# Modulation scale and shift as columns, two weight blocks read early, and small loads re-queued in a one-core decoder block

## The chip, the cores and the metric

The kernel runs on one NeuronCore of a Trainium2 chip. The metric is the device time of one execution in microseconds, lower is better. Engine names are those of the profile: PE is TensorE (PEld its weight loads), DVE is VectorE, ACT is ScalarE, POOL is GpSimd, SP is SyncE, which here only issues transfers. "SPq" is SP's queue of DMA issues.

## The reference

One layer of a conditioned decoder block over 256 tokens of width 1024, all float32:

```python
mod = silu(c) @ w_ada + b_ada                     # c: (1, 1024), w_ada: (1024, 6144)
sh1, sc1, gt1, sh2, sc2, gt2 = split(mod, 6)
h = rms_norm(x, g_pre_mix) * (1.0 + sc1) + sh1
y = hybrid_mixer(h)       # q, k, v, u, g_att, g_ssm = split(h @ w_in): attention with 8 heads,
                          # diagonal state-space branch with GLU, gated sum, w_out
x = x + gt1 * rms_norm(y, g_post_mix)
h = rms_norm(x, g_pre_ffn) * (1.0 + sc2) + sh2
y = moe_ffn(h)            # top 4 of 32 experts, clamped SwiGLU
x = x + gt2 * rms_norm(y, g_post_ffn)
```

## The kernel before

**Weights.** Every weight of the mixer part comes as a block of 2 MB (1024 rows by 512 columns) into one of four slots of the tile `ring`. The list `MIX` is the order in which SP issues them, block n going into slot n mod 4: `sc1a, sc1b, sh1a, sh1b, u, gt1a, q, gt1b, k, sh2a, v, sh2b, sc2a, ...`. The names `sc1a` to `gt2b` are halves of `w_ada`; `u, q, k, v, ga0, ...` are blocks of `w_in`. SP's program is one sequence: it waits until the slot's last block has been read (semaphore `ada_part` for a block of `w_ada`, `fill_done` for the others), issues, and goes on to the next (line 536). Ahead of block number 8 it also issues `bias_rows` (line 525), a copy inside HBM that writes one line per head 128 times over. After the mixer the expert weights stream through `ring_w` (line 542).

**Modulation.** `ada_parts(n)` (lines 719 and 723) multiplies `cond_b` with a block of `w_ada`, adds `b_ada` from `b_rows` with four more matmuls, and leaves partial sums on 4 of 128 partitions. `copy_ada(n)` on ACT takes them to SBUF (line 1292). `ada_sum(n)` (line 729) sums them with the matrix `firsts`, so that the result stands on all 128 partitions as a row of 512. `empty_ada(n)` on DVE folds it into a row such as `row_a` (line 1569).

**Start of the mixer.** `x` is multiplied by its rms factor and by `row_a` (line 1577), `sh1` is added from PSUM (lines 1585, 1586), the result is turned with 16 transposes (line 776), ACT copies it to `hT` (line 1304), and only then the products with `w_in` begin: half of `u` at line 804, the rest through `features` (line 740) and `tokens` (line 753). `turn_bc` (lines 762, 769) turns the parameters of the state-space branch, which DVE pads (lines 1542 to 1553). `bline` is the row of position biases (line 703), from which `bias_rows` is made. Behind `v` a loop over 8 heads follows, whose first instruction on PE is line 821.

**Banks.** A product b of a `w_in` block goes to PSUM bank 4 or 5; `ADA_BANK` names the bank of each modulation block.

Of the kernel before, what the change touches and what calls it, by code (L numbers as in the profile page):

```python
# [16 lines left out]
P = 128  # L17
# [32 lines left out]
C_HOT = C_DIAG + NE  # L50
# [5 lines left out]
MIX = ["sc1a", "sc1b", "sh1a", "sh1b", "u", "gt1a", "q", "gt1b", "k", "sh2a", "v", "sh2b", "sc2a", "sc2b",  # L56
       "ga0", "ga1", "gs0", "gs1", "gt2a", "glu", "gt2b", "ao", "so", "wo0", "wo1"]
ADA = ["sc1a", "sc1b", "sh1a", "sh1b", "gt1a", "gt1b", "sh2a", "sh2b", "sc2a", "sc2b", "gt2a", "gt2b"]
ADA_BANK = [4, 5, 6, 3, 6, 7, 0, 1, 2, 3, 0, 1]
# [120 lines left out]
def build(nc, x, c, rel_bias, w_ada, b_ada, g_pre_mix, g_post_mix, g_pre_ffn, g_post_ffn, w_in,  # L180
# [4 lines left out]
    with ctx:  # L185
# [13 lines left out]
        small = sb("small", [P, 832])  # L199
# [84 lines left out]
        vrow = attn_flat[0:64, 0:P]  # L284
# [39 lines left out]
        def little(n):  # L324
            sm[0] += n
            assert sm[0] <= 832
            return small[:, sm[0] - n:sm[0]]

        vcol = little(60)
        ldt, cond_c, dcol = vcol[:, 0:16], vcol[:, 16:24], vcol[:, 24:28]  # L330
        are, aim = vcol[:, 28:44], vcol[:, 44:60]
        ss = little(2)
# [14 lines left out]
        top = little(16).rearrange("p (a e) -> p a e", a=TT)  # L347
# [10 lines left out]
        b_rows_in, g_pre_in, g_mix_in, g_ffn_in, g_post_in = (  # L358
            sem("b_rows_in"), sem("g_pre_in"), sem("g_mix_in"), sem("g_ffn_in"), sem("g_post_in"))
# [16 lines left out]
        h_turned, hT_ready, rT_ready = sem("h_turned"), sem("hT_ready"), sem("rT_ready")  # L376
# [118 lines left out]
        def _(sp):  # L495
# [17 lines left out]
            sp.dma_start(vrow[16:24, :], c.rearrange("o (k p) -> (o k) p", p=P)).then_inc(vec_in, 16)  # L513
            sp.dma_start(vrow[24:28, :], ssm_d.rearrange("o (k p) -> (o k) p", p=P)).then_inc(vec_in, 16)
            sp.dma_start(vrow[28:44, :], ssm_a_re[0].rearrange("(s a) p -> s (a p)", a=2)).then_inc(vec_in, 16)
            sp.dma_start(vrow[44:60, :], ssm_a_im[0].rearrange("(s a) p -> s (a p)", a=2)).then_inc(vec_in, 16)
            sp.dma_start(ldt_in, ssm_log_dt[0].rearrange("(s a) -> s a", a=2)).then_inc(vec_in, 16)
# [61 lines left out]
        def _(pool):  # L579
# [10 lines left out]
            pool.dma_start(row_g[:, :], broadcast(g_post_mix, 0, D)).then_inc(g_mix_in, 16)  # L590
# [20 lines left out]
            pool.wait_ge(scaled, 1)  # L611
# [72 lines left out]
        def _(pe):  # L684
# [17 lines left out]
            pe.wait_ge(hot_in, 16)
            pe.matmul(bank[6][0:HEADS, 0:N_HOT], relb, hot,
                      start=True, stop=True).then_inc(bline_done, 1)

            def ada_parts(n):
# [4 lines left out]
                if n == 0:  # L711
                    pe.wait_ge(cond_ready, 1)
                    pe.wait_ge(b_rows_in, 16)
                w = slot(arrive(ADA[n]), 8)
                o = bank[ADA_BANK[n]]
                r = ADA_ROW[ADA[n]]
                for k in range(KD):
                    q = k % 4
                    pe.matmul(o[32 * q:32 * q + 32, :], cond_b[:, k, :], w[:, k, :], start=k < 4, stop=False,  # L719
                              tile_position=(0, 32 * q), skip_group_check=True)  # L720
                for q in range(4):
# [36 lines left out]
            def turn_bc():  # L758
                pe.wait_ge(bc_padded, 1)
                for r in range(2):  # L760
                    for j in range(4):
                        mm = pe.transpose(bank[r][:, j * P:(j + 1) * P],
# [9 lines left out]
            def turn_h(g):  # L772
                for kk in range(2):
                    for a in range(TT):
                        k = 2 * g + kk
                        mm = pe.transpose(bank[6 + g % 2][:, kk * T + a * P:kk * T + (a + 1) * P],
                                          xs[:, a, k * P:(k + 1) * P], ident)
                mm.then_inc(h_turned, 1)

            ada_parts(0)  # L780
            ada_parts(1)
            ada_sum(0)
            ada_sum(1)
            pe.wait_ge(bline_ready, 1)
            ada_parts(2)
            ada_parts(3)
            ada_sum(2)
            ada_sum(3)

            pe.wait_ge(normed, 1)  # L790
            turn_h(0)
            turn_h(1)
            wu = slot(arrive("u"), 8)
            out_u = free_bank(0)
            for half in range(2):
                if half:
                    pe.wait_ge(normed, 2)
                    for g in (2, 3):
                        pe.wait_ge(hT_ready, g - 1)
                        turn_h(g)  # L800
                for k in range(4 * half, 4 * half + 4):
                    pe.wait_ge(hT_ready, k // 2 + 1)
                    for m in range(2):
                        mm = pe.matmul(out_u[:, m * T:(m + 1) * T], wu[:, k, m * P:(m + 1) * P], hT[:, k, :],
                                       start=k == 0 and m == 0, stop=k == 7, skip_group_check=True)
            mm.then_inc(fill_done, 1)
            turn_bc()

# [454 lines left out]
        def _(act):  # L1263

            for r, b in enumerate((ssm_b_re, ssm_b_im)):
                act.dma_start(b_in[:, r, :, :], b[0].rearrange("(s a) p c -> (a p) s c", a=2)).then_inc(param_in, 16)
            act.dma_start(hot, const[0:BUCKETS + 1, C_HOT:C_HOT + N_HOT]).then_inc(hot_in, 16)
            for r, cc in enumerate((ssm_c_re, ssm_c_im)):
                act.dma_start(c_in[:, r, :, :], cc[0].rearrange("(j g) c p -> (g c) j p", j=4)).then_inc(param_in, 16)
            act.wait_ge(b_rows_clear, 1)  # L1270
            act.dma_start(b_rows[0:len(ADA), :], b_ada.rearrange("o (r n) -> (o r) n", n=512)).then_inc(b_rows_in, 16)
            act.dma_start(row_a[:, :], broadcast(g_pre_mix, 0, D)).then_inc(g_pre_in, 16)
# [9 lines left out]
            act.wait_ge(bline_done, 1)  # L1282
            act.wait_ge(vrow_turned, 1)
            act.activation(bline, bank[6][0:HEADS, 0:N_HOT], ACT.Copy).then_inc(bline_ready, 1)
# [640 lines left out]
```

## Time and profile before

| what | value |
|---|---|
| median of 3 runs | 1293.37 us (1291.06 to 1296.54) |
| the profiled execution | 1293.19 us, its span 1291.3 us |
| PE busy | 1160.0 us, 90% of the span |
| DVE, ACT, POOL busy | 295.2, 149.4, 136.2 us |
| moved by DMA | 467.09 MB, 362 GB/s over the span |

The profile shows one execution. Its times run from the start of the span. 1.9 us of the execution's own time lie outside the span. The busy shares are means over stages with different limits, so a change at the start has to be read in the rows of the start.

### The profile page before, as it was taken

The page shows a single profiled execution, that of the slowest core. Times are in us where ns is not written, and L with a number is a line of the kernel's source. Part 1 is how long each engine was busy: PE and PEld are TensorE (multiplying, and loading weights), DVE is VectorE, ACT ScalarE, POOL GpSimd, SP SyncE. Part 2 cuts the span into 40 slices and gives each one's busy share as a digit, 9 for nine tenths or more (in the row PEclk, how much of TensorE's full clock was granted, in tenths as well). Part 3 has the DMA queues.
Part 4 walks back from the last instruction along what each step waited for, and adds up shares of the span by engine and source line. Part 5 has one row for each costly group of instructions (what it writes and reads, how often), then busy time and mean ns, then how long its engine had stood idle before and what let it go on. Part 6 is the DMA issues. An engine that isn't in the chain of part 4 may idle for free.

```text
span 1291.3 us, 16893 instructions
## 1 busy us (share of the span) xinstructions
PE 1160.0 (90%) x6975; PEld 583.3 (45%) x6975; DVE 295.2 (23%) x595; ACT 149.4 (12%) x316; POOL 136.2 (11%) x199
## 2 busy tenths in 40 slices
PE   3899999996999999979999799999799998889885
PEld 0574776754455433334444244443344443345332
DVE  4263995224120211100211101011011111001102
ACT  2211111102011101100010001010010110001001
POOL 4441786102000000000000000000000000000000
PEclk9899999996899999989999999999899999899977
DMA  9987534193679999999999999999999999999995
GB/s 318 357 297 264 211 112 183 61 390 131 284 296 422 420 421 421 421 421 410 414 422 421 421 421 406 420 421 421 421 421 412 421 421 421 421 413 422 422 421 247
DMA packets 88883, 467.09 MB, mean 362 GB/s; under 512 B 12451, under 2 KB 13560, under 8 KB 39652
## 3 DMA queue, kind: packets, MB, share of 16 engines
q1 hardware_dynamic: 81632, 459.70, 87.6%
q0 software_dynamic: 1760, 5.11, 1.2%
q10 hardware_dynamic: 5412, 1.16, 0.4%
q8 instruction: 57, 0.93, 0.3%
q14 instruction: 22, 0.18, 0.0%
HBM read 464.88 MB, written 3.16 MB: 362 GB/s over the span
## 4 chain that ended last, share of the span: by engine, by line
PE 44%; SPq 38%; DMA 12%; issue 3%; DVE 2%; ACT 1%; POOL 0%; DVEq 0%; ACTq 0%
SPq L542 36%; PE psum L740 11%; DMA ring_w<-in_w_exp_out 10%; PE psum L1135 4%; PE psum L1028 4%; PE psum L1032 4%; PE psum L1037 3%; PE psum L753 3%; DMA ring<-in_w_ada 2%; PE psum L719 1%; PE psum L970 1%; PE psum L1064 1%; PE psum L1167 1%; SPq L536 1%; PE psum L1127 1%
## 5 line engine op out<-in xcount | busy, mean ns | idle before, releaser
L1032 PE MATMUL psum<-ring_w,xe 128*64 128x512 f32 x960 | 213.0, 596 | 7.0 <-DMA ring_w<-in_w_exp_in 7.0
L1830 DVE TENSOR_SCALAR row_a<-psum 128x512 f32<-128x512 f32 (+1 forms) x37 | 22.1, 598 | 642.0 <-PE psum L1051 454.5
L1037 PE MATMUL psum<-ring_w,xe 128*32 128x256 f32 x1536 | 109.3, 432 | 38.6 <-DMA ring_w<-in_w_exp_in 37.3
L1032 PEld LDWEIGHTS psum<-ring_w,xe 128*64 128x64 f32 x960 | 65.8, 137 | 145.9 <-issue 119.5
L1137 PE MATMUL psum<-ring_w,aT 128*64 128x512 f32 x480 | 116.8, 608 | 5.8 <-DMA ring_w<-in_w_exp_out 5.4
L1028 PE MATMUL psum<-ring_w,xe 128*128 128x512 f32 x256 | 114.3, 598 | 3.9 <-DMA ring_w<-in_w_exp_in 3.8
L594 POOL TENSOR_SCALAR small<-small 128x1 f32<-128x1 f32 x8 | 1.5, 193 | 986.7 <-ACT row_g L1473 961.2
L740 PE MATMUL psum<-hT,ring 128*128 128x256 f32 x416 | 94.9, 384 | 0.0
L1037 PEld LDWEIGHTS psum<-ring_w,xe 128*32 128x32 f32 x1536 | 48.7, 119 | 95.6 <-DMA ring_w<-in_w_exp_in 60.1
L1409 ACT ACTIVATE row_b<-row_a 128x512 f32<-128x512 f32 (+1 forms) x37 | 20.5, 554 | 559.3 <-DVE row_a L1830 559.3
L740 PEld LDWEIGHTS psum<-hT,ring 128*128 128x128 f32 x416 | 77.6, 190 | 15.1 <-issue 5.4
L1028 PEld LDWEIGHTS psum<-ring_w,xe 128*128 128x128 f32 x256 | 47.2, 190 | 66.2 <-issue 52.7
L970 PE MATMUL psum<-route,hT 128*128 128x192 f32 (+2 forms) x352 | 67.4, 342 | 0.0
L970 PEld LDWEIGHTS psum<-route,hT 128*128 128x128 f32 x352 | 57.0, 203 | 21.5 <-issue 18.6
L1127 PE MATMUL psum<-ring_w,aT 128*32 128x256 f32 x768 | 53.6, 403 | 9.3 <-DMA ring_w<-in_w_exp_out 9.3
L1137 PEld LDWEIGHTS psum<-ring_w,aT 128*64 128x64 f32 x480 | 30.9, 138 | 61.4 <-issue 53.1
L1135 PE MATMUL psum<-ring_w,aT 128*128 128x512 f32 x128 | 56.5, 594 | 1.6 <-issue 1.6
L1807 DVE TENSOR_SCALAR route<-cst,route 128x128 f32<-128x128 f32 x66 | 19.9, 343 | 164.3 <-PE psum L1149 164.3
L1169 PE MATMUL psum<-b_b,pickT 64*128 64x256 f32 (+1 forms) x464 | 46.8, 393 | 3.8 <-ACT b_b L1428 2.7
L740 PE MATMUL psum<-work,ring 128*128 128x256 f32 x192 | 44.2, 392 | 4.8 <-issue 2.8
L740 PEld LDWEIGHTS psum<-work,ring 128*128 128x128 f32 x192 | 37.3, 196 | 12.3 <-issue 3.8
L1169 PEld LDWEIGHTS psum<-b_b,pickT 64*128 64x128 f32 (+1 forms) x464 | 35.4, 185 | 10.0 <-issue 9.0
(301 smaller groups left out, 1005.6 us busy)
## 6 DMA issues: line engine op xcount, KB each, us to landing
ring_w<-in_w_exp_in SPq DMA_DIRECT2D x256, 1024.0 KB, 26.3
ring_w<-in_w_exp_out SPq DMA_DIRECT2D x128, 1024.0 KB, 26.6
ring<-in_w_ada SPq DMA_DIRECT2D x12, 2048.0 KB, 15.4
ring<-in_w_in SPq DMA_DIRECT2D x8, 2048.0 KB, 16.0
ring<-in_w_out SPq DMA_DIRECT2D x2, 2048.0 KB, 12.2
ring<-in_w_glu SPq DMA_DIRECT2D x1, 2048.0 KB, 8.1
ring<-in_w_att_out SPq DMA_DIRECT2D x1, 2048.0 KB, 8.1
ring<-in_w_ssm_out SPq DMA_DIRECT2D x1, 2048.0 KB, 9.7
```

What stands on the lines that cost most here:

```text
L542: sp.dma_start(slot_w(n % SLOTS), moe_source(e, which, k)).then_inc(w_in_sem[n % SLOTS], 16)
L740: mm = pe.matmul(out_b[:, m * T:(m + 1) * T], w[:, k, col:col + P], rhs[:, k, :], start=k == 0, stop=k == k_n - 1)
L753: mm = pe.matmul(out_b[:, :], lhs[:, k, a * P:(a + 1) * P], w[:, k, :], start=k == 0, stop=k == KD - 1)
L970: mm = pe.matmul(out_b[:, j * w:(j + 1) * w], h2[:, a, k * P:(k + 1) * P], pick[:, g % 2, a, 0:w], start=a == 0, stop=a == TT - 1)
L1028: mm = pe.matmul(bank[b], rows[:, k, :], w[:, FF * b + 512 * h:FF * b + 512 * h + 512], start=k == 0, stop=False, skip_group_check=True)
L1032: mm = pe.matmul(bank[b][64 * n:64 * n + 64, :], rows[:, k, :], w[:, FF * b + 512 * n:FF * b + 512 * n + 512], start=k == 0, stop=False, t ...
L1037: mm = pe.matmul(bank[0][32 * n:32 * n + 32, 256 * b:256 * b + 256], rows[:, k, :], w[:, FF * b + 256 * n:FF * b + 256 * n + 256], start=k ...
L1127: mm = pe.matmul(bank[2][32 * n:32 * n + 32, 0:256], aT[:, c % 4, j, 32 * s:32 * s + 32], w[:, D * j + 256 * n:D * j + 256 * n + 256], sta ...
L1135: mm = pe.matmul(bank[(2, 0)[n]], lhs, rhs, start=first, stop=last, skip_group_check=True)
L1137: mm = pe.matmul(bank[2][64 * n:64 * n + 64, :], lhs[:, 64 * (s // 2):64 * (s // 2) + 64], rhs, start=first, stop=last, tile_position=(0, ...
L1169: mm = pe.matmul(acc(a, m), turned[rows], y, start=False, stop=p == NE - 1, tile_position=(rows.start, 0), skip_group_check=True)
L1830: ts(g, gate[:, 0:w], LIMIT, None, ALU.min).then_inc(g_ready, 1)
```

## The change

1. `MIX` becomes `sc1a, sh1a, u, q, sc1b, sh1b, k, gt1a, gt1b, v, sh2a, sh2b, sc2a, sc2b, ...`: the weights of `u` and `q` are the third and fourth block.
2. The first four modulation blocks are no longer spread over partitions as rows. `ada_columns` makes columns of them (one value for each partition), and their bias comes by `vcol`. ACT and DVE apply scale and shift while they copy the turned `x` out of PSUM; `x` is only multiplied by its rms factor before it is turned.
3. `half_of` runs the first half (k 0 to 3) of `u` and of `q` as soon as the first half of `hT` is there, before blocks `sc1b` and `sh1b` are worked on. The second halves come after them.
4. The loads of `b_in`, `c_in` and `hot` move from ACT's queue to SP's, behind `sh1b` and ahead of `k`; the small vectors move from SP's queue to ACT's. The broadcast of `g_pre_mix` is gone; that of `g_post_mix` comes when POOL has begun the tables.
5. `turn_bc` stands between the second halves of `u` and `q`; the matmul of `bline` stands ahead of the second half of `u`; modulation blocks 6 and 7 stand behind `v`.

```diff
-MIX = ["sc1a", "sc1b", "sh1a", "sh1b", "u", "gt1a", "q", "gt1b", "k", "sh2a", "v", "sh2b", "sc2a", "sc2b",
+MIX = ["sc1a", "sh1a", "u", "q", "sc1b", "sh1b", "k", "gt1a", "gt1b", "v", "sh2a", "sh2b", "sc2a", "sc2b",
-ADA_BANK = [4, 5, 6, 3, 6, 7, 0, 1, 2, 3, 0, 1]
+ADA_BANK = [6, 7, 6, 7, 6, 7, 0, 1, 2, 3, 0, 1]
+AS_COLUMNS = 4
...
+        def fill_bank(f):
+            return bank[f - FILL[("q", 0)]] if FILLS[f][0] == "q" else bank[4 + f % 2]
...
+                if name == "k":
+                    sp.dma_start(hot, const[0:BUCKETS + 1, C_HOT:C_HOT + N_HOT]).then_inc(hot_in, 16)
+                    for r, b in enumerate((ssm_b_re, ssm_b_im)):
+                        sp.dma_start(b_in[:, r, :, :], b[0].rearrange("(s a) p c -> (a p) s c", a=2)).then_inc(param_in, 16)
+                    for r, cc in enumerate((ssm_c_re, ssm_c_im)):
+                        sp.dma_start(c_in[:, r, :, :], cc[0].rearrange("(j g) c p -> (g c) j p", j=4)).then_inc(param_in, 16)
                 if n == 2 * MIX_SLOTS:
                     sp.wait_ge(bias_out, 16)
...
-                for q in range(4):
+                for q in range(4 if n >= AS_COLUMNS else 0):
...
+            def ada_columns(n):
+                pe.wait_ge(ada_copied, n + 1)
+                for j in range(4):
+                    mm = pe.matmul(bank[ADA_BANK[n]][:, 2 * j:2 * j + 2], ada_acc[:, n % 2, j * P:(j + 1) * P], firsts[:, 0:2],
+                                   start=True, stop=True)
+                mm.then_inc(ada_done, 1)
...
+            ada_parts(0)
+            for a in range(TT):
+                pe.wait_ge(normed, a + 1)
+                for k in range(KD):
+                    mm = pe.transpose(bank[k // 2][:, k % 2 * T + a * P:k % 2 * T + (a + 1) * P],
+                                      xs[:, a, k * P:(k + 1) * P], ident)
                 mm.then_inc(h_turned, 1)
+            ada_columns(0)
             ada_parts(1)
+            ada_columns(1)
+            def half_of(name, half):
+                w = slot(MIX.index(name) % MIX_SLOTS, 8)
+                for b in range(2):
+                    out_b = fill_bank(FILL[(name, b)])
                     for m in range(2):
+                        for n, k in enumerate((4 * half, 4 * half + 2, 4 * half + 1, 4 * half + 3)):
+                            if name == "u" and b == 0 and m == 0:
+                                pe.wait_ge((hT_ready, hT_act)[n % 2], 2 * half + n // 2 + 1)
+                            col = (2 * b + m) * P
+                            mm = pe.matmul(out_b[:, m * T:(m + 1) * T], w[:, k, col:col + P], hT[:, k, :],
+                                           start=half == 0 and m == 0 and n == 0, stop=half == 1 and n == 3,
+                                           skip_group_check=True)
+                    if half:
+                        mm.then_inc(fill_done, 1)
+            for name in ("u", "q"):
+                arrive(name)
+                half_of(name, 0)
+            for n in (2, 3):
+                ada_parts(n)
+                ada_columns(n)
+            pe.wait_ge(relb_ready, 16)
+            pe.wait_ge(hot_in, 16)
+            pe.wait_ge(ada_emptied, 3)
+            pe.matmul(bank[6][0:HEADS, 0:N_HOT], relb, hot, start=True, stop=True).then_inc(bline_done, 1)
+            half_of("u", 1)
             turn_bc()
+            half_of("q", 1)
...
-            for n, name in enumerate(("u", "q", "k", "v")):
+            for n, name in enumerate(("k", "v")):
                 arrive(name)
                 for b in range(2):
...
                     if b == 0:
                         ada_parts(4 + n)
...
-            ada_parts(8)
+            ada_parts(6)
+            ada_sum(6)
+            ada_parts(7)
             pe.wait_ge(ada_emptied, 6)
             scores(0)
+            ada_sum(7)
+            ada_parts(8)
+            scores(1)
             ada_sum(8)
             ada_parts(9)
-            scores(1)
             ada_sum(9)
```

On DVE the column form of a block and the copy to `hT` are:

```diff
+            def ada_column(n):
+                half = n // 2
+                k = slice(4 * half, 4 * half + 4)
+                dve.wait_ge(ada_done, n + 1)
+                sums_in = bank[ADA_BANK[n]][:, 0:8:2]
+                if ADA[n][:2] == "sh":
+                    tt(h_shift[:, k], h_shift[:, k], sums_in, ALU.add).then_inc(ada_emptied, 1)
+                else:
+                    chain(tt(h_scale_b[:, k], h_scale_b[:, k], sums_in, ALU.add))
+                    tt(h_scale[:, k], h_scale[:, k], h_scale_b[:, k], ALU.mult).then_inc(ada_emptied, 1)
+            for half in range(2):
+                ada_column(2 * half)
+                ada_column(2 * half + 1)
+                dve.wait_ge(h_turned, TT)
+                dve.wait_ge(ada_emptied, 2 * half + 2)
+                for k in (4 * half, 4 * half + 1):
+                    ts(hT[:, k, :], bank[k // 2][:, k % 2 * T:k % 2 * T + T], h_scale[:, k:k + 1], h_shift[:, k:k + 1],
+                       ALU.mult, ALU.add).then_inc(hT_ready, 1)
```

## Rows read from the trace of the kernel before

**Rows 1.** The page: the chain that ended last, by engine.
```profile
PE 44%; SPq 38%; DMA 12%; issue 3%; DVE 2%; ACT 1%; POOL 0%; DVEq 0%; ACTq 0%
```
**Rows 2.** Chain that ended last, 0 to 130 us: start, length, what.
```profile
17.12 20.05 DMA ring<-in_w_ada
37.21 3.64 PE psum L719 x16
...
54.67 0.87 PE psum L762 x8
...
56.42 1.85 PE psum L719 x16
58.27 0.22 PE psum L723 x8
58.49 7.11 PE psum L740 x32
...
83.40 6.91 PE psum L740 x32
...
99.48 0.86 PE psum L729 x2
...
125.16 1.06 PE psum L821 x8
```
**Rows 3.** Timeline of PE, 0 to 60 us: start, length; idle time before it.
```profile
21.25 3.64 PE L719 MATMUL psum<-ring,work 128*32 128x512 f32 x16 [8.77 <-DMA ring<-in_w_ada]
...
37.21 3.64 PE L719 MATMUL psum<-ring,work 128*32 128x512 f32 x16 [3.16 <-DMA ring<-in_w_ada]
```
**Rows 4.** The page, DMA queues: packets, MB, share of 16 engines' span.
```profile
q10 hardware_dynamic: 5412, 1.16, 0.4%
```
**Rows 5.** DMA view, issues at 65.63, 82.57, 143.69, 41.34 us: last column us to landing.
```profile
ring<-in_w_in SPq DMA_DIRECT2D x1, 2048.0 KB, 10.0
...
ring<-in_w_in SPq DMA_DIRECT2D x1, 2048.0 KB, 9.3
...
ring<-in_w_ada SPq DMA_DIRECT2D x1, 2048.0 KB, 8.2
...
ring<-in_w_ada SPq DMA_DIRECT2D x1, 2048.0 KB, 19.4
```
**Rows 6.** Timeline of SP: its issues around `bias_rows`.
```profile
41.34 2.34 SPq L536 DMA_DIRECT2D ring<-in_w_ada  x1
43.73 5.30 SPq L525 DMA_DIRECT2D bias_rows<-bias_line  x1
65.63 0.37 SPq L536 DMA_DIRECT2D ring<-in_w_in  x1
```
**Rows 7.** Timeline of POOL: the first reads of `bias_rows`.
```profile
69.90 2.13 POOL L624 DMA_DIRECT2D work<-bias_rows  x4 [20.44 <-DMA bias_rows<-bias_line]
```
**Rows 8.** Stretches of 1 or 4 us; the last three columns are PE clock, DMA share, GB/s.
```profile
60.00:61.00 1.00, 1.00 (x6) 0.87 (x6) 0.00 (x0) 0.00 (x0) 0.00 (x0) 1.00 0.54 211
...
220.00:224.00 4.00, 4.00 (x11) 3.25 (x12) 0.00 (x0) 0.00 (x0) 1.19 (x2) 0.57 1.02 413
```
**Rows 9.** Timeline of PE: products after idle times of 2.85 and 1.97 us.
```profile
219.93 8.83 PE L740 MATMUL psum<-work,ring 128*128 128x256 f32 x32 [2.85 <-issue]
...
255.77 14.08 PE L740 MATMUL psum<-work,ring 128*128 128x256 f32 x64 [1.97 <-DVE work L1688]
```
**Rows 10.** Timeline of ACT and DVE: copy of partial sums; padding of parameters, first and last.
```profile
58.56 0.60 ACT L1292 ACTIVATE work<-psum 128x512 f32<-128x512 f32 x1 [0.91 <-PE psum L723]
...
19.48 0.42 DVE L1542 TENSOR_TENSOR work<-work,small 128x256 f32<-128x256 f32 x1
...
22.94 1.24 DVE L1553 TENSOR_SCALAR work<-work,cst 128x256 f32<-128x256 f32 x4
```
**Rows 11.** Timeline of PE: 8 products with 32 moving columns, clock 0.5.
```profile
311.08 3.62 PE L947 MATMUL psum<-route,work 128*128 128x32 f32 x16 [0.69 <-ACT work L1381]
```

More of the change, by code:

```diff
@@ L53 @@
 C_N = C_QUART + 2 * P
-MIX = ["sc1a", "sc1b", "sh1a", "sh1b", "u", "gt1a", "q", "gt1b", "k", "sh2a", "v", "sh2b", "sc2a", "sc2b",
+MIX = ["sc1a", "sh1a", "u", "q", "sc1b", "sh1b", "k", "gt1a", "gt1b", "v", "sh2a", "sh2b", "sc2a", "sc2b",
        "ga0", "ga1", "gs0", "gs1", "gt2a", "glu", "gt2b", "ao", "so", "wo0", "wo1"]
-ADA = ["sc1a", "sc1b", "sh1a", "sh1b", "gt1a", "gt1b", "sh2a", "sh2b", "sc2a", "sc2b", "gt2a", "gt2b"]
-ADA_BANK = [4, 5, 6, 3, 6, 7, 0, 1, 2, 3, 0, 1]
+ADA = ["sc1a", "sh1a", "sc1b", "sh1b", "gt1a", "gt1b", "sh2a", "sh2b", "sc2a", "sc2b", "gt2a", "gt2b"]
+ADA_BANK = [6, 7, 6, 7, 6, 7, 0, 1, 2, 3, 0, 1]
+AS_COLUMNS = 4
 ADA_ROW = {n: 2 * ["sh1", "sc1", "gt1", "sh2", "sc2", "gt2"].index(n[:3]) + (n[3] == "b") for n in ADA}
@@ L346, in build @@
         key_col, rank, over = little(1), little(1), little(1)
[L347 removed]
+        top = lam.rearrange("p (a e) -> p a e", a=TT)
         topx = little(16).rearrange("p (a e) -> p a e", a=TT)
@@ L1263, in _ @@
         def _(act):
[L1265 to L1269, printed above, removed]
+            act.dma_start(vrow[16:24, :], c.rearrange("o (k p) -> (o k) p", p=P)).then_inc(vec_in, 16)
+            act.dma_start(ldt_in, ssm_log_dt[0].rearrange("(s a) -> s a", a=2)).then_inc(vec_in, 16)
+            act.dma_start(vrow[24:28, :], ssm_d.rearrange("o (k p) -> (o k) p", p=P)).then_inc(vec_in, 16)
+            act.dma_start(vrow[28:44, :], ssm_a_re[0].rearrange("(s a) p -> s (a p)", a=2)).then_inc(vec_in, 16)
+            act.dma_start(vrow[44:60, :], ssm_a_im[0].rearrange("(s a) p -> s (a p)", a=2)).then_inc(vec_in, 16)
+            act.dma_start(vrow[60:68, :], g_pre_mix.rearrange("o (k p) -> (o k) p", p=P)).then_inc(vec_in, 16)
+            act.dma_start(vrow[68:76, :], b_ada[:, 0:D].rearrange("o (k p) -> (o k) p", p=P)).then_inc(vec_in, 16)
+            act.dma_start(vrow[76:84, :], b_ada[:, D:2 * D].rearrange("o (k p) -> (o k) p", p=P)).then_inc(vec_in, 16)
             act.wait_ge(b_rows_clear, 1)
             act.dma_start(b_rows[0:len(ADA), :], b_ada.rearrange("o (r n) -> (o r) n", n=512)).then_inc(b_rows_in, 16)
-            act.dma_start(row_a[:, :], broadcast(g_pre_mix, 0, D)).then_inc(g_pre_in, 16)
             act.wait_ge(vcol_ready, 1)
@@ L1297, in _ @@
                 act.wait_ge(squares, n + 1)
-            for n in range(4):
-                copy_ada(n)
-            for g in range(4):
-                act.wait_ge(h_turned, g + 1)
-                act.activation(hT[:, 2 * g:2 * g + 2, :].rearrange("p k t -> p (k t)"), bank[6 + g % 2][:, :],
-                               ACT.Copy).then_inc(hT_ready, 1)
+            for half in range(2):
+                copy_ada(2 * half)
+                copy_ada(2 * half + 1)
+                act.wait_ge(h_turned, TT)
+                act.wait_ge(ada_emptied, 2 * half + 2)
+                for k in (4 * half + 2, 4 * half + 3):
+                    act.activation(hT[:, k, :], bank[k // 2][:, k % 2 * T:k % 2 * T + T], ACT.Identity, bias=h_shift[:, k:k + 1],
+                                   scale=h_scale[:, k:k + 1]).then_inc(hT_act, 1)
+            act.wait_ge(bline_done, 1)
+            act.activation(bline, bank[6][0:HEADS, 0:N_HOT], ACT.Copy).then_inc(bline_ready, 1)
+            act.wait_ge(bline_ready, 1)
+            act.dma_start(bias_line, bline).then_inc(bias_out, 16)
             def empty(name, b, dst, func=ACT.Copy, scale=1.0):
@@ L1515, in _ @@
             dve.wait_ge(trig_ready, 1)
+            V.do(ts(h_scale_b, h_scale_b, 1.0, None, ALU.add))
+            for a in range(TT):
+                dve.wait_ge(rstd_ready, a + 1)
+                ts(xs[:, a, :], xs[:, a, :], rstd[:, a:a + 1], None, ALU.mult).then_inc(normed, 1)
             chain(tt(m1, rho, ec, ALU.mult))
@@ L1601, in _ @@
             dve.sem_inc(tables_ready, 1)
-            for n in range(6, 10):
+            for n in range(AS_COLUMNS, 10):
                 empty_ada(n)
```

134 lines of the change are left out of this document (40 added, 94 removed).

## Prediction

> **What bounds the kernel now.** First the page's chain that ended last: 44% PE, 38% SP's queue [rows 1]. The second is the expert stage, whose loads follow each other without a gap and begin when the mixer and the routing are through; whatever moves the end of the mixer moves the end of the kernel by as much. Then the same chain in order of time over the first 130 us [rows 2]. Its longest piece is one wait of 20.05 us for blocks of `w_ada`; it ends at 37.21, when `sh1b` is there. Behind it the chain is nearly all PE: from 58.49 each piece follows the last, through 83.40 (first product of `k`), to 125.16, where the loop over heads begins. So to 37 us loads bound it, then PE. PE does little while it waits: its timeline shows the first block's work at 21.25 after 8.77 us idle and the fourth's at 37.21 after 3.16 us [rows 3]. Blocks land (37.21 - 21.25) / 3 = 5.3 us apart.
>
> **What the new order does at the front.** Two half products are 16 matmuls each, as long as one piece of 32 records, 7.1 us [rows 2]. Of PE's work 14.2 us thus move into the time before `sh1b` lands. The row sum of 0.86 us [rows 2] becomes four matmuls with two moving columns. No row shows these. Bounds: 0.86 us, as before, and half of 3.62 = 1.8 us from eight matmuls of 32 columns at the half clock [rows 11]; I take 0.9, since PE is at full clock there. The bias matmuls of four blocks, 0.22 us each [rows 2], go.
>
> When do the loads land? ACT's queue took 0.4% of the span, 5.2 us of all 16 engines [rows 4], nearly all of it at the start. Its big parts move behind `sh1b` (`b_in`, `c_in`, `hot`) or go (`g_pre_mix`). The 0.5 MB of `g_post_mix` also leave the front: a quarter of a block, 1.3 us. First block: 21.25 - 5.2 - 1.3 = 14.7. Bounds: 21.25 if the emptied front gives nothing, and 13.3 if cst, x and the block (3.5 MB) run from 2.2 us on at 2.1 MB in 5.3 us. Then `sh1a` 20.0, `u` 25.3, `q` 30.6, `sc1b` 35.9, `sh1b` 41.2.
>
> PE from there: the first block's parts 14.7 to 18.3 (3.64 us as at 21.25, [rows 3]); 16 transposes at 0.87 for 8, 1.7 us; column sums 0.9; second block 1.85; its copy on ACT 0.60 [rows 10] and 0.15 for the hand-overs; sums 0.9; DVE and ACT bring the first half of `hT`, about 1 us, in time for `u`. Start of `u` at 25.4. Then 7.1 + 7.1 for the half products (39.6); two blocks, each 1.85 + 0.75 + 0.9, 7.0 (46.6), both landed by then; `bline` 0.85 (47.5), as one 512-column sum; second half of `u` 7.1 (54.6); `turn_bc` 2 x 0.87 (56.3); second half of `q` 7.1: `k` can begin at **63.4**. The padding on DVE before `turn_bc` takes 22.94 + 1.24 - 19.48 = 4.7 us [rows 10]; it hides beside `u` if the parameters are there by 49.8. Before, `k` began at 83.4 with blocks 4 and 5 and their sums already done, 2 x (1.85 + 0.22 + 0.86) = 5.9 us. The lead at this point is 83.4 - 63.4 - 5.9 = **14.1 us**.
>
> **What is late next.** `q` and `u` hold their slots until their second halves are done. So `k` (slot of `u`) is issued at 54.6 and lands 8.2 us later, as a block alone [rows 5], at 62.8: just in time. `gt1a` (slot of `q`) is issued only at 63.4. SP is one sequence: behind `gt1a` wait `bias_rows`, `gt1b` and `v`, though the slots of `gt1b` and `v` have long been free. Before, SP issued `bias_rows` at 43.73 and `k` only at 65.63 [rows 6], and nothing on PE waited. Landing of the first of a train: 9.3 us after its issue [rows 5], `gt1a` at 72.7. `bias_rows`: before, `gt1b` landed at 41.34 + 19.4 = 60.7 [rows 5, 6], `bias_rows` at 69.9 [rows 7], 9.2 later, and `k`, issued at 65.63, at 75.6, 5.8 later [rows 5]. While it ran the DMA share was 0.54 [rows 8], but the next block did not get by. Bounds of its delay: 5.3 us, the time of 2 MB at full share, and 10.6, twice that at half share; I take the 9.2 that the rows show. So `bias_rows` at 81.9, `gt1b` at 87.7, `v` at 81.9 + 5.8 + 5.3 = **93.0**.
>
> A share of 0.54 looks like half of the engines. The Trainium skill gives a rule for it (DMA: Bandwidth & Descriptors, "Why a DMA increments its semaphore by 16 and not by 1"): a copy is spread over the largest number of engines up to 16 that divides its slowest dimension, here 8 heads, so 8 engines. By that rule the trace agrees, and by its section on queues ("Queues, rings and completion order") each engine takes its descriptors in ring order, so every later block waits for its parts on those 8. With the rule the wait for `v` is real; without it the first rival below has its case.
>
> PE: first product of `k` to 70.5, idle 2.2 us until `gt1a`, block 4 in 2.1 (74.8), second product 6.9 (81.7), sum 0.9 (82.6), then idle until 93.0: **10.4 us**. An idle time of 2.85 us before left the granted clock at 0.57 for 4 us [rows 8] and the next product took 8.83 us in place of 7.11, one of 1.97 us did not (64 records in 14.08) [rows 9]. So 1.7 us more behind the wait. From `v` on: the old stretch from the sum at 99.48 to 125.16 is 25.7 us [rows 2]; it now holds two blocks (4.1) and one sum (0.9) more, and two copies (0.7 each) that nothing covers, because the sums of blocks 6 and 9 stand right behind their parts or ahead of the head loop: 32.1 us. The loads of `sc2a`, `sc2b` and `ga0`, issued from 103.9 on, land some 3 to 8 us before their use. Head loop at 93.0 + 1.7 + 32.1 = **126.8**, against 125.16: +1.6 us.
>
> Behind it nothing is changed, and from 126 us PE works on without a wait for loads. Sum: 1293.19 of the profiled execution (span 1291.3 and 1.9 around it) + 1.6 = **1294.8 us**. Its time is 0.2 below the median of the runs shown, which I leave out. About 0.5% (6.5 us) is what a measurement of this kernel tells from no change.
>
> **Rivals.**
> - *`v` is not held up.* If blocks pass beside `bias_rows` on the idle half of the engines, `v` lands at 63.4 + 9.3 + 2 x 5.3 = 83.3, the wait is 0.7 us and the clock stays: 9.7 + 1.7 us less, 1283.4 us, faster. For it: share 0.54. Against it: `k` landed 5.8 us behind `bias_rows`, a whole block's time. 15%.
> - *Parameters late* (the case of the other side). The four loads of 128 KB stand behind `sh1b` in SP's queue, in runs of 64 and 256 bytes. It decides from 49.8 us on. On ACT's queue beside all the rest they had landed by DVE's first use at 19.48, at most 18.8 us after the start; behind 41.2 that is 60.0, padding to 64.7 and `turn_bc` 10.1 us late, and with it `gt1a` and `v`: 1304.9 us, slower. Against it: their whole share is within the 5.2 us of [rows 4], which gives 46.4. 9%.
> - *The emptied front gives nothing.* Blocks land as before, `u` third at 21.25 + 2 x 5.3 = 31.9; `k` begins 6.5 us later, and so does all behind it: 1301.3. Against it: the packets that leave are real engine time in a stretch with full queues. 6%.
> - *Earlier front, shorter `bias_rows` delay, or both, or PE at `u` sooner*: a gain of over 6.5 us without either being the whole. 4%.
>
> **How the numbers follow.** The likeliest case, lead lost again in the wait for `v`, has 66%. Its terms give -5 (front 1.4 us earlier, `bias_rows` 3 us shorter in effect, no fall of the clock) to +6 (column sums at 1.8 us at two places of the path, 1.7 us for a second fall of the clock at the wait for `gt1a`, `bias_rows` 10.6): 1290 to 1301, likeliest 1294.8. With the rivals: faster 0.19 (15 + 4), slower 0.15 (9 + 6), same 0.66. The range reaches down to the first rival; it leaves out the second, most of the third and the tails, together under 2 in 10: **1283 to 1301**.
>
> **What would show it.** In the profile of the changed kernel: the first PE record of line 719's group near 15 us; `u` near 25; `k`'s first product near 63; an idle time of about 10 us before the first product of `v`, ended by `ring` from `w_in`; the head loop near 127. Wrong would be: no such wait (first rival), a wait for DVE before `turn_bc` (second), first block near 21 (third).

## The result and the profile after

The changed kernel takes **1302.12 us** (median of 4 runs, 1300.56 to 1302.89) against 1292.53 us (4 runs) of the kernel before: ratio 1.0074, 95% interval 1.0059 to 1.0089. That is 9.6 us slower, more than the 0.5% (6.5 us) that were called "no change", 7.3 us above the predicted 1294.8 and 1.1 us above the upper end of its range. The profiled execution took 1302.89 us (span 1301.1), 9.7 us more than that of before, so the two traces can be compared without a correction.

The page's chain that ended last, and its row on ACT's queue, of the changed kernel [rows 1, 4 for before]:

```profile
q10 hardware_dynamic: 208, 0.08, 0.0%
...
PE 43%; SPq 36%; DMA 13%; issue 3%; DVE 2%; ACT 2%; POOL 0%; ACTq 0%; DVEq 0%
```

Timeline of PE in the changed kernel (start, length, idle time before it and what ended it); lines L723, L751, L764 and L836 are L719, L740, L753 and L821 of before:

```profile
13.50 3.42 PE L723 MATMUL psum<-ring,work 128*32 128x512 f32 x16 [3.46 <-DMA ring<-in_w_ada]
...
22.75 1.05 PE L738 MATMUL psum<-work 128*128 128x2 f32 x8 [0.72 <-ACT work L1307]
24.80 14.05 PE L804 MATMUL psum<-hT,ring 128*128 128x256 f32 x64 [0.99 <-DVE hT L1585]
38.78 1.92 PE L723 MATMUL psum<-ring,work 128*32 128x512 f32 x16
...
47.00 8.86 PE L804 MATMUL psum<-hT,ring 128*128 128x256 f32 x32
...
64.74 7.17 PE L751 MATMUL psum<-hT,ring 128*128 128x256 f32 x32 [0.22 <-DMA ring<-in_w_in]
72.73 1.92 PE L723 MATMUL psum<-ring,work 128*32 128x512 f32 x16 [0.81 <-DMA ring<-in_w_ada]
...
95.59 8.55 PE L764 MATMUL psum<-ring,hT 128*128 128x512 f32 x16 [12.76 <-DMA ring<-in_w_in]
...
129.85 1.13 PE L836 MATMUL psum<-work 32*128 32x256 f32 x8
...
226.47 9.68 PE L751 MATMUL psum<-work,ring 128*128 128x256 f32 x32 [4.62 <-issue]
...
399.89 5.80 PE L1188 MATMUL psum<-b_b,pickT 64*128 64x256 f32 x32
```

Read beside [rows 2, 3, 9]: the first block's work starts at 13.50 instead of 21.25, `k` at 64.74 instead of 83.40. Then PE stands still for 12.76 us until `v` is there, and the loop over heads begins at 129.85 instead of 125.16. SP and POOL show what `v` waits for. Timeline of SP [rows 6 for before]:

```profile
55.90 0.37 SPq L544 DMA_DIRECT2D ring<-in_w_in  x1
64.55 0.37 SPq L544 DMA_DIRECT2D ring<-in_w_ada  x1
64.96 0.78 SPq L533 DMA_DIRECT2D bias_rows<-bias_line  x1
65.79 8.84 SPq L544 DMA_DIRECT2D ring<-in_w_ada  x1
74.67 5.75 SPq L544 DMA_DIRECT2D ring<-in_w_in  x1
```

These are `k`, `gt1a`, `bias_rows`, `gt1b` and `v`. SP itself stood 8.84 us in the issue of `gt1b`. Timeline of POOL, the first reads of `bias_rows` [rows 7 for before], and the chain that ended last (start, length, what) over the same stretch:

```profile
84.34 2.12 POOL L631 DMA_DIRECT2D work<-bias_rows  x4 [38.22 <-DMA bias_rows<-bias_line]
```

```profile
64.55 8.04 DMA ring<-in_w_ada
...
74.67 20.88 DMA ring<-in_w_in
```

So `gt1a` landed at 72.6, `bias_rows` at 84.3, 11.7 us later, and `v` at 95.6, another 11.3 later, which are two blocks (`gt1b`, `v`) at 5.6 each. `v` took 20.9 us from its issue; a block alone takes 8.2 [rows 5].

**Where the 9.7 us are.** +4.7 at the head loop (129.85 - 125.16). +2.7 more by the end of the first product of `ao` (name of the block from `w_att_out`): it ends at 226.47 + 9.68 = 236.15, before at 219.93 + 8.83 = 228.76, in all +7.4. +2.9 more in one group of 32 products in the expert stage, 5.80 us here and 3.07 us in the trace of before, of which this is the row in its timeline of PE:

```profile
392.32 3.07 PE L1169 MATMUL psum<-b_b,pickT 64*128 64x256 f32 x32
```

Its end is 405.69 against 395.39: +10.3. The end of the span is +9.8, so 0.5 is given back later.

### The profile page after: what moved, and what is told of

Same layout as the page of the kernel before. It is cut to its first block, busy times and chain, and to the rows that moved or that the text cites. A ratio compares the mean times of both kernels' runs of the same rounds, so it can differ in the third digit from the quotient of the medians.

```text
span 1301.1 us, 16884 instructions
## 1 busy us (share of the span) xinstructions
PE 1161.6 (89%) x6967; PEld 588.0 (45%) x6967; DVE 282.7 (22%) x600; ACT 149.1 (11%) x316; POOL 129.2 (10%) x199
## 4 chain that ended last, share of the span: by engine, by line
PE 43%; SPq 36%; DMA 13%; issue 3%; DVE 2%; ACT 2%; POOL 0%; ACTq 0%; DVEq 0%
SPq L550 36%; DMA ring_w<-in_w_exp_out 10%; PE psum L751 8%; PE psum L1154 4%; PE psum L1047 4%; PE psum L1051 4%; PE psum L764 3%; PE psum L1056 3%; PE psum L804 2%; DMA ring<-in_w_in 2%; PE psum L723 2%; PE psum L989 1%; PE psum L1083 1%; PE psum L1186 1%; PE psum L1146 1%
## 5 line engine op out<-in xcount | busy, mean ns | idle before, releaser
L751 PE MATMUL psum<-hT,ring 128*128 128x256 f32 x320 | 73.6, 385 | 0.2 <-DMA ring<-in_w_in 0.2
L751 PEld LDWEIGHTS psum<-hT,ring 128*128 128x128 f32 x320 | 59.5, 190 | 12.0 <-issue 4.0
L1188 PE MATMUL psum<-b_b,pickT 64*128 64x256 f32 (+1 forms) x464 | 50.5, 421 | 3.8 <-ACT b_b L1454 2.7
L751 PE MATMUL psum<-work,ring 128*128 128x256 f32 x192 | 45.0, 397 | 6.6 <-issue 4.6
L751 PEld LDWEIGHTS psum<-work,ring 128*128 128x128 f32 x192 | 38.0, 200 | 14.2 <-issue 5.6
```

Of the source, the lines that this page charges most:

```text
L751: mm = pe.matmul(out_b[:, m * T:(m + 1) * T], w[:, k, col:col + P], rhs[:, k, :], start=k == 0, stop=k == k_n - 1)
L1188: mm = pe.matmul(acc(a, m), turned[rows], y, start=False, stop=p == NE - 1, tile_position=(rows.start, 0), skip_group_check=True)
```

## Experiments

Rows of a profile show one execution, which need not be the median one; e2's is the slowest of its ten (1298.56 us against a median of 1292.75), so its rows overstate what e2 usually loses. All medians are of runs on the same chip as runs of the kernel before (medians 1292.45 to 1292.89). Two theories stood against each other at first: **the queue** (SP issues `bias_rows` and `gt1b` ahead of `v` and only when `q`'s slot is free, and `v` lands behind both) and **the lateness of PE** (the new work in PE's stream, narrow sums, copies and falls of the clock, costs the time, whatever the queue does).

| kernel | median us (runs) | ratio, 95% interval | idle before `v` | head loop starts |
|---|---|---|---|---|
| changed | 1302.12 (4) | 1.0074, 1.0059 to 1.0089 | 12.76 | 129.85 |
| e5, changed once more | 1303.30 (4) | 1.0076, 1.0057 to 1.0094 | 13.02 | 133.06 |
| e1, `bias_rows` with 128 as the outer dimension | 1299.25 (6) | 1.0040, 1.0027 to 1.0053 | 10.21 | 130.29 |
| e2, `bias_rows` behind `v` | 1292.75 (10) | 0.9997, 0.9981 to 1.0013 | 1.61 | 126.74 |
| e3, `bias_rows` twice | 1313.63 (4) | 1.0156, 1.0135 to 1.0177 | 23.11 | 142.05 |
| e4, `gt1b` and `v` ahead of `k` | 1286.77 (4) | 0.9947, 0.9930 to 0.9963 | none | 118.43 |
| e6, e4 without the early halves | 1299.55 (6) | 1.0049, 1.0033 to 1.0066 | none | 131.37 |
| e7, e4 with filler products | 1285.59 (4) | 0.9953, 0.9934 to 0.9972 | none | 115.51 |
| e8, e4 with two sums moved | 1285.54 (4) | 0.9948, 0.9931 to 0.9964 | none | 113.71 |
| e9, e4 + e7 + e8 | 1285.72 (6) | 0.9955, 0.9938 to 0.9972 | none | 113.50 |
| e10, kernel before, `bias_rows` twice | 1301.35 (4) | 1.0071, 1.0057 to 1.0086 | none (6.30 before `k`) | 131.19 |

### e1: the copy with 128 as its outer dimension

```diff
-                    sp.dma_start(bias_rows[:, :, 0:N_HOT],
-                                 bias_line.rearrange("h (o n) -> h o n", o=1).broadcast_to([HEADS, P, N_HOT])
+                    sp.dma_start(bias_rows[:, :, 0:N_HOT].rearrange("h p n -> p h n"),
+                                 bias_line.rearrange("h (o n) -> o h n", o=1).broadcast_to([P, HEADS, N_HOT])
```

> The changed kernel, except that the copy bias_rows has its dimensions in another order (128 rows outermost, then 8 heads), so that it should run on all DMA engines and not on half of them. Theory A (PE's wait of 12.8 us for v is the time of bias_rows in front of gt1b and v in SP's queue): bias_rows needs about 5.5 us and not 11.7, v lands some 5 to 6 us sooner, the wait shrinks to about 7 us, the head loop begins near 124.5 us, total near 1296.5 us. Rival B (v is late because SP issues it late or because the blocks themselves are slow; the copy passes beside them): the wait stays at 12 to 13 us, total near 1302 us.

Timeline of POOL, then of PE, in e1:

```profile
83.39 2.13 POOL L631 DMA_DIRECT2D work<-bias_rows  x4 [35.82 <-DMA bias_rows<-bias_line]
```

```profile
26.24 15.74 PE L804 MATMUL psum<-hT,ring 128*128 128x256 f32 x64 [0.99 <-DVE hT L1585]
...
75.65 1.92 PE L723 MATMUL psum<-ring,work 128*32 128x512 f32 x16 [0.72 <-DMA ring<-in_w_ada]
...
95.97 8.62 PE L764 MATMUL psum<-ring,hT 128*128 128x512 f32 x16 [10.21 <-DMA ring<-in_w_in]
```

`bias_rows` came 83.4 - 75.6 = 7.8 us behind `gt1a` instead of 11.7, and nothing else of the kernel was touched. The wait shrank by 2.6 us, the median by 2.9. The two blocks behind the copy took 12.6 us instead of 11.3, so a part of the 3.9 us is not passed on. This execution's first halves took 15.74 us instead of 14.05, which moved `k` later (67.76). The form of the copy is thus a cost of its own, but only a fifth of the wait: with a quicker copy PE still waits 10 us for `v`.

### e2, e3 and e4: the same copy behind `v`, twice, and `v` ahead of `k`

```diff
# e2
-                if n == 2 * MIX_SLOTS:
+                if name == "sh2a":
                     sp.wait_ge(bias_out, 16)
# e3: bias_rows is (2 * HEADS, P, 512), POOL waits for one copy more
+                    for copy in range(2):
+                        sp.dma_start(bias_rows[HEADS * copy:HEADS * copy + HEADS, :, 0:N_HOT],
# e4: e2's line, the small parameters ahead of n == 8, and
-            for n, name in enumerate(MIX):
+            for n in [*range(6), 8, 9, 6, 7, *range(10, len(MIX))]:
```

> The changed kernel, except that SP issues bias_rows behind v. Theory A: gt1b and v follow gt1a directly, v lands near 83.5 us, PE waits about 1 us and its clock does not fall (1.6 us); sh2a and sh2b, now behind the copy, may cost 1 to 3 us. The head loop begins near 118 us and not at 129.9, and the end moves by the same 10 to 12 us, total 1290 to 1292 us. Rival B: the wait stays near 12 us. Rival C (half of the loss lies behind the head loop and is no consequence of the wait: the wait for the block ao at 222 us and the half clock in the first expert products): head loop near 118 us, but then again some 5 us lost against the kernel before, total near 1291 us; under A alone the gain over the kernel before would be 7 us, 1286 us.

> The changed kernel, except that bias_rows is copied twice (the second time to a place of its own that nobody reads), both times ahead of gt1b. Theory A: v lands another 10 to 12 us later, PE waits some 23 to 24 us for it, the head loop begins near 141 us, total 1312 to 1314 us. Rival B: the wait for v stays at 12 to 14 us, total near 1303 us.

> The changed kernel, except for the order in which SP issues: gt1b and v, whose slots are free since sc1b and sh1b were read, right behind the small parameters, then k, gt1a, then bias_rows, then sh2a and the rest; slots and PE's order stay. Theory A: v is there long before its use; PE waits at most 1 us each for k and gt1a; nothing else; the head loop begins near 115 us, 10 us before that of the kernel before. If the end moves by the same, 1287 us against 1302 of the changed kernel and 1282.5 if the 5 us lost behind the head loop in the changed kernel were chance. Rival C as in the run before: 1287 us. Rival B: no better than the changed kernel by more than 3 us.

Timeline of PE in e2, then in e3, then in e4:

```profile
87.09 7.13 PE L764 MATMUL psum<-ring,hT 128*128 128x512 f32 x16 [1.61 <-DMA ring<-in_w_in]
...
120.82 2.79 PE L723 MATMUL psum<-ring,work 128*32 128x512 f32 x16 [2.72 <-DMA ring<-in_w_ada]
```

```profile
106.36 9.98 PE L765 MATMUL psum<-ring,hT 128*128 128x512 f32 x16 [23.11 <-DMA ring<-in_w_in]
```

```profile
67.88 7.17 PE L751 MATMUL psum<-hT,ring 128*128 128x256 f32 x32 [0.34 <-DMA ring<-in_w_in]
...
75.75 1.92 PE L723 MATMUL psum<-ring,work 128*32 128x512 f32 x16 [0.69 <-DMA ring<-in_w_ada]
...
85.69 7.03 PE L764 MATMUL psum<-ring,hT 128*128 128x512 f32 x16
```

and the timelines of SP and then of POOL in e4, where the group of two at 47.42 is `v` and then `k`, so that `v` no longer stands behind `q`'s slot:

```profile
47.42 11.87 SPq L544 DMA_DIRECT2D ring<-in_w_in  x2
67.58 0.37 SPq L544 DMA_DIRECT2D ring<-in_w_ada  x1
67.99 0.78 SPq L533 DMA_DIRECT2D bias_rows<-bias_line  x1
```

```profile
86.38 2.13 POOL L631 DMA_DIRECT2D work<-bias_rows  x4 [39.05 <-DMA bias_rows<-bias_line]
```

The wait follows the queue: 23.11, 12.76, 1.61 and none, for two copies, one, none ahead of `v`, and `v` ahead of all of it. A second copy costs 10.35 us of wait and 11.5 us of time. In e2 the copy is not gone, only moved: it now stands in front of `sh2a` and what follows, and PE waits for these instead (0.49, 1.38 and 2.72 us, and the block behind the last of them takes 2.79 us in place of 1.92), so the head loop still starts at 126.74. In e4 the copy's delay meets loads that are issued early enough. From head loop to end e4 takes as long as the kernel before: 1285.0 - 118.43 = 1166.6 and 1291.3 - 125.16 = 1166.1. PE's own new work is in e4 unchanged, so the lateness of PE falls as the cause.

In e3 the copies can be seen by themselves. Timeline of SP in e3 (both copies, `gt1b`, `v`), the second copy's issue in the chain that ended last, then stretches of 2 us in e3 (columns as in [rows 8]):

```profile
65.58 9.80 SPq L534 DMA_DIRECT2D bias_rows<-bias_line  x2
75.42 9.88 SPq L545 DMA_DIRECT2D ring<-in_w_ada  x1
85.34 5.58 SPq L545 DMA_DIRECT2D ring<-in_w_in  x1
```

```profile
66.40 8.97 SPq L534
```

```profile
78.00:80.00 2.00, 2.00 (x11) 1.77 (x10) 0.00 (x0) 0.00 (x0) 0.00 (x0) 1.00 0.53 204
...
86.00:88.00 2.00, 0.00 (x0) 0.00 (x0) 0.00 (x0) 0.00 (x0) 0.00 (x0) 1.00 0.98 276
88.00:90.00 2.00, 0.00 (x0) 0.00 (x0) 0.00 (x0) 0.00 (x0) 0.00 (x0) 0.56 1.02 393
```

From 72 to 86 us the DMA share stays between 0.47 and 0.58. From 66.40 on SP stands in the issue of the next transfer, 8.97 us in that of the second copy and 9.88 us in that of `gt1b`, and reaches `v` at 85.34; only then is the share full. In the changed kernel it stood 8.84 us in `gt1b` and reached `v` at 74.67, 10.67 us sooner: 10.0 of these are SP's longer time in issues, the rest is that e3's execution was 0.6 us later at the first copy. From its issue `v` took 20.98 us in e3 and 20.88 in the changed kernel. This says where the second copy's price appears. It does not show that being held in an issue is the cause: a `v` issued sooner would have stood behind the same copies, and no run separates the two. The size of the price agrees with the stretches: 2044 KB at 204 GB/s are 10.3 us (an estimate from these rows), against the 10.35 measured. The stretches also show PE's granted clock while PE stood still from 83.3 us on: 1.00 from 86 to 88 us, 0.56 in the next stretch.

### e5: the changed kernel once more

No edit. It asks whether the two losses behind the head loop come again.

> The changed kernel once more, unaltered, on another occasion. Theory C1 (the 4.62 us idle before the first product with ao and the half clock in the expert products near 400 us are chance: how the loads run side by side and when the clock falls): at least one of the two looks different here, while the wait for v (12.8 us) comes back within 1.5 us. Theory C2 (they are consequences of the change): both come back, the idle time at 4 us or more, and the products after it at 9.6 us or more.

Timeline of PE in e5:

```profile
24.57 15.74 PE L804 MATMUL psum<-hT,ring 128*128 128x256 f32 x64 [0.99 <-DVE hT L1585]
...
97.18 10.16 PE L764 MATMUL psum<-ring,hT 128*128 128x512 f32 x16 [13.02 <-DMA ring<-in_w_in]
...
229.38 8.83 PE L751 MATMUL psum<-work,ring 128*128 128x256 f32 x32 [4.32 <-issue]
```

The wait for `v` is stable. The group of 5.80 us in the expert stage took 3.07 us here, so that loss is of one execution, not of the change. The wait of over 4 us before `ao` came again. The halves at the front took 15.74 us: this varies too.

### e6: how much the early halves are worth

```diff
-            for name in ("u", "q"):
-                arrive(name)
-                half_of(name, 0)
             for n in (2, 3):
                 ada_parts(n)
                 ada_columns(n)
+            for name in ("u", "q"):
+                arrive(name)
+                half_of(name, 0)
```

> The run with v issued early, except that the first halves of u and q stand behind the modulation blocks sc1b and sh1b and not ahead of them: loads, slots and everything else as there. Theory A+ (the early halves are worth what PE would idle until sh1b lands near 41 us): 14.2 us of products move from before to behind 41 us, PE idles 2 to 4 us for sc1b near 30 to 36 us and some 3 us for sh1b; k's first product near 75 us and not 67.9, total 6.5 to 8 us above that run, 1293.5 to 1295 us. Rival D (the lead is mostly that of the earlier loads and of the column form, not of the early halves): less than 4 us above that run, under 1291 us.

Timeline of PE in e6:

```profile
35.88 3.64 PE L723 MATMUL psum<-ring,work 128*32 128x512 f32 x16 [11.36 <-DMA ring<-in_w_ada]
...
80.65 7.17 PE L751 MATMUL psum<-hT,ring 128*128 128x256 f32 x32 [0.19 <-DMA ring<-in_w_in]
```

`k` starts 12.8 us later than in e4, and the time is 12.8 us longer. The early halves do fill the wait for the modulation blocks (11.36 us of idleness appear without them), and they keep the clock up over it: without them the blocks of 1.92 us take 3.64. These 12.8 us are more than the 6.5 to 8 that were expected, mostly for the second reason: the two blocks and their sums took 5.1 us more than in e4 (2 x 3.64 and 1.86 + 1.87 us, against 2 x 1.92 and 2 x 1.05).

### e7, e8 and e9: the small losses of e4

```diff
# e7: keep_busy(bank, times) is a product of ident with 256 columns whose result nothing reads
+            keep_busy(4, 1)        # before each wait for normed, and ahead of ada_columns(1)
+            keep_busy(4, 2)        # ahead of the first half of u
...
             for n in (2, 3):
                 ada_parts(n)
+                pe.wait_ge(ada_emptied, n)
+                keep_busy(9 - n, 1)
                 ada_columns(n)
# e8
             ada_parts(6)
-            ada_sum(6)
             ada_parts(7)
+            ada_sum(6)
...
             ada_parts(9)
-            ada_sum(9)
...
                 inputs_to_states(h)
+                if h == 0:
+                    ada_sum(9)
```

> The run with v issued early, plus seven products with 256 columns whose result nobody reads, in the gaps of PE between 16 and 47 us (0.4 us each at full clock; the gaps there are 0.4 to 1 us). Theory E (the clock falls to half near 27 and near 51 us because PE does little in the stretch before, each time costing 1.7 us): the first halves take 14.05 us and not 15.74, the second half of u 7.1 and not 8.86; the added products cost up to 1.5 us in all; total 2 to 3 us below that run, 1284 us. Rival (the falls have to do with something else): the products of u and q stay at 15.74 and 8.86, total 1287 to 1289 us.

> The run with v issued early, except that the sums of modulation blocks 6 and 9 stand one step later (behind the parts of block 7, and behind the first instruction of the head loop), so that other work covers the copy on ACT. The two idle times of 0.72 us go: total 1.4 us less, 1285.4 us, if nothing behind it is bound by DVE or ACT; no change if the end is set by chance in the expert stage more than by this.

> The three edits together: v and gt1b issued early and bias_rows behind gt1a, the seven extra products that keep PE's clock up, the two sums moved. If they add: both falls of the clock (3.4 us) and both idle times of 0.72 us are gone, but k, which lands 8.6 us after the second half of u whatever is done, takes some 2 us back. Some 3 us less than the first edit alone, 1283.5 us; if each only moves the wait to k, 1285.5 us as each of them alone.

All three versions are e4 with these edits. Timeline of PE in e7, then in e9:

```profile
25.61 14.05 PE L810 MATMUL psum<-hT,ring 128*128 128x256 f32 x64
...
47.82 7.17 PE L810 MATMUL psum<-hT,ring 128*128 128x256 f32 x32
...
65.72 7.17 PE L751 MATMUL psum<-hT,ring 128*128 128x256 f32 x32 [2.08 <-DMA ring<-in_w_in]
```

```profile
48.06 8.86 PE L810 MATMUL psum<-hT,ring 128*128 128x256 f32 x32
```

Both front stretches ran at full clock in e7, but 2.08 us came back as a wait for `k`: its issue hangs on `u`'s slot, and it took 10.7 us from its issue at 55.02, against about 9 in e4 (issued by 59.3, used at 67.88). That the fillers kept the clock isn't shown. In e9, with the same fillers, the second half of `u` took 8.86 us again, and without any filler it took 7.17 us in e3, and the first halves 14.05 us in the changed kernel and in e8. The three versions are not faster than e4 beyond what the intervals hold (0.9947, 0.9953, 0.9948, 0.9955). In e8's profile the head loop started 4.7 us earlier than in e4's, of which one sum (1.0 us) is only moved behind it and 1.7 us are first halves that ran at full clock; but `k` was waited for (1.95 us), and the median gained 1.2. With `k` no longer early, what is gained ahead of it turns into that wait. e4's edit alone is the result: about 0.5% under the kernel before.

### e10: does the same copy cost the kernel before anything?

e3's edit in the kernel before, where `bias_rows` stands in front of `k`.

> The kernel before, with bias_rows copied twice (the second copy read by nobody), both ahead of k as the one is. Theory A says that there the copy was covered: k landed at 75.6 us and was used at 83.4, 8 us of cover. A second copy of 9 to 11 us uses that up and 1 to 3 us more: PE waits 1 to 4 us for k, perhaps as much for sh2a, total 1294 to 1298 us, against 11 us for the same second copy in the changed kernel. If the copy's time were felt wherever it stands, 1302 to 1304 us.

Timeline of PE in e10:

```profile
87.65 8.76 PE L741 MATMUL psum<-hT,ring 128*128 128x256 f32 x32 [6.30 <-DMA ring<-in_w_in]
```

It cost 8.5 us in the medians, more than the 1 to 5 us that were expected. In the kernel before `k` landed at 75.6 and was used at 83.40 [rows 2, 5], a cover of 7.8 us; here it was issued at 63.59, 2.0 us sooner, and landed at 87.6, 12.0 us later, so that the cover was used up, PE waited 6.30 us, and the clock fell behind the wait for another 1.7. From its issue `k` took 24.0 us instead of 10.0, so the second copy cost more here than the 10.35 us of e3; why is not shown. The order before thus had room for a delay and the new order has none: there the second copy's 10.35 us passed on whole. (This profile's execution took 1297.51 us, 3.8 under its median, so its rows understate the usual loss.)

## Why the prediction was wrong

In the profiled execution the kernel is 8.1 us later than the sum: 3.1 at the head loop and 5.0 behind it. Two steps failed. The delay by `bias_rows` was sized at 9.2 us and measured 11.7. And the part behind the head loop, put at nothing because nothing is changed there and PE "works on without a wait for loads", was 5.1 us longer than before in this profile and 2.9 in e5's.

- **The front was right.** First block 13.50 (14.7 predicted, bounds 13.3 and 21.25; the terms given for the lower bound, 3.5 MB from 2.2 us on at 2.1 MB in 5.3 us, make 11.0 and not 13.3), start of `u` 24.80 (25.4), the halves 14.05 (14.2), column sums 0.88 to 0.99 from their start to the next group's (0.9). The third rival (the emptied front gives nothing) and the second (parameters late) did not occur: `turn_bc` followed the half of `u` without a wait. 
- **"`k` can begin at 63.4": 64.74.** Of the sum's steps one was mis-sized: the second half of `u` took 8.86 us, not 7.1. The prediction allowed a fall of the clock only behind idle times near 2.85 us. Here PE had no gap over 0.72 us between 39 and 47 us, yet the clock fell. It did not reach `v`, and that is luck: `gt1a` was issued at 64.55 instead of 63.4, but landed 8.04 us later and not 9.3, so at 72.6 as predicted (72.7). Stretches of the changed kernel:

```profile
46.00:48.00 2.00, 2.00 (x6) 0.95 (x7) 1.75 (x5) 1.48 (x3) 0.12 (x1) 0.82 0.77 295
48.00:50.00 2.00, 2.00 (x6) 1.53 (x6) 1.86 (x6) 0.00 (x0) 0.00 (x0) 0.50 0.80 238
50.00:52.00 2.00, 2.00 (x9) 1.72 (x8) 1.93 (x8) 0.00 (x0) 0.00 (x0) 0.83 0.01 4
```

- **"Lead lost again in the wait for `v`": the mechanism was right, its size was off.** e2, e3 and e4 show the queue to be the cause. The failed term is the delay by `bias_rows`, taken as 9.2 with bounds 5.3 and 10.6: it was 11.7, above the upper bound, so `v` came at 95.6, not 93.0. The 9.2 was read in the kernel before between the landings of `gt1b` and `bias_rows`, where the copy had been issued 17 us before `gt1b` landed, with nothing issued behind it until 65.63. Here it was issued 8 us before `gt1a` landed, with `gt1b` and `v` right behind. e4 separates the two differences: there too it was issued 8 us before `gt1a` landed (75.6), but nothing was issued behind it until 85.02, and it came 10.8 us behind `gt1a` (86.38), 10.5 in e6. So most of the excess over 9.2 comes without blocks behind the copy, and "2 MB at half share" was a fair size for the copy alone; the last 1 us, above the upper bound, goes with the blocks behind it.
- **The half share.** The first rival (`v` passes beside the copy and lands at 83.3) is refuted by the landing at 95.6. An idle half of the engines is not what decides. In e3 half of their time goes unused for 14 us, while `v` is not yet issued. In the changed kernel the DMA share is 0.90 or more from 76 us on, while the copy has not landed until 84.3, and `v` still comes 11.3 us behind it. One of these stretches:

```profile
80.00:82.00 2.00, 2.00 (x11) 1.77 (x10) 0.00 (x0) 0.00 (x0) 0.00 (x0) 1.00 1.04 352
```

  e1 gives the copy 128 as its outer dimension and it lands 3.9 us sooner. The Trainium skill (DMA: Bandwidth & Descriptors, "Why a DMA increments its semaphore by 16 and not by 1") has a copy spread over as many engines, up to 16, as divide its slowest dimension: 8 before the edit, 16 after; e1 agrees with it, by 7.8 us against 11.7, and so does the share of 0.53 in e3.
- **From `v` to the head loop: right.** 95.59 to 129.85 is 34.3 us, predicted 1.7 + 32.1 = 33.8.
- **"Behind it nothing is changed": this step failed.** 2.7 us are the `ao` block. The prediction read the 2.85 us of [rows 9] as a gap without a cause; it is a wait for the load. `ao` was issued at 211.72 in the kernel before and landed 8.1 us later, at 219.8, just ahead of its use at 219.93. In the changed kernel it took 9.9 us. The page's rows of DMA issues, before and then changed (last column us to landing):

```profile
ring<-in_w_att_out SPq DMA_DIRECT2D x1, 2048.0 KB, 8.1
```

```profile
ring<-in_w_att_out SPq DMA_DIRECT2D x1, 2048.0 KB, 9.9
```

- The rest (2.9 us in one group, 0.5 given back) is the fall of the clock near 400 us, which e5 did not have although it was as slow in the median. So it explains this one profile, not the change. In e5 the head loop itself came 3.2 us later than in the first profile (a first half at half clock, a longer fall behind `v`). What is stable over both: the wait of about 13 us and the slow `ao`.

**What stays open.** Why `ao` lands in 7.9 to 8.4 us in some profiles (before, e2, e4, e6, e7, e8, e10) and in 9.2 to 9.9 in others (changed, e5, e1, e3, e9). Lateness is not it (e6's head loop is as late as that of the changed kernel, 8.4 us), nor is the wait for `v` (e9 has none and took 9.3). Its price is 1.5 to 2.7 us at the first product of `ao` (e5, changed). Open too is how much of the loss behind the head loop belongs to the new order. From the head loop to the end the profiles of the changed kernel, e1 to e7 took 1166.6 to 1171.3 us, those with the order of before 1166.1 (before) and 1164.5 (e10); two profiles are too few to call the difference the order's.

## What to carry to other kernels

When loads are issued in one sequence, a slot that frees later holds up every load behind its own, also those whose slots are long empty: after a change of order, look in the timeline of the issues for the load that is needed next and for what stands ahead of it. Here the early halves, worth 12.8 us in an order that did not hold `v` up (e6 against e4), and a new wait of 12.8 us stood side by side in a total of +0.7%, and moving `v` ahead of the hold-up and the copy behind it gave 15 us. An idle gap that the profile puts down to "issue" may be a load too: compare the landing of the block before calling it fixed.

## What the runs showed of the hardware

- The clock can fall without a long idle time. In a stretch of modulation blocks (32 columns wide), column sums with two moving columns and gaps of at most 0.72 us, the clock was at half by 48 us and the next product took 8.86 us instead of 7.17; at 24 us the same kind of stretch gave 14.05 us in one execution and 15.74 in the next. The second half of `u` escaped it in two profiles, e7 with filler products and e3 without any; with them it was slow again in e9.
- In the idle time of 23 us in e3 (from 83.3 us) the granted clock was 1.00 up to 88 us and 0.50 from 90 us on. The product of `v` behind it took 9.98 us, behind 13.02 us it took 10.16, behind 12.76 us 8.55, behind 10.21 us 8.62. After equal idle times of 2.64 us the first product of `ao` took 8.83 us in e2 and 7.14 in e10, so the length of the gap alone does not tell what the product costs.
- A sum by four products with two moving columns (0.88 us from its start at 19.23 to the next group) costs as much as one with 512 columns (0.86 [rows 2]).
- Around the broadcast copy inside HBM SP stood long in its issues: 8.84 us in that of the block behind one copy, 8.97 in that of a second copy and 9.88 in that of the block behind it (e3), but 3.17 us in that of the block behind e1's form of the copy. The second copy of 2 MB cost 10.35 us of wait in e3. Two blocks of the same size behind one copy took 5.6 us each.
